# The begin of a decoder layer: x ahead of the constants, 512 value columns per token tile

### What does this kernel compute?

```python
def layer(x, ...):
    xn = rmsnorm(x, norm_mix_g)
    u, v, bg, cg, xin, ga, gb = jnp.split(xn @ w_in, IN_SPLITS, axis=-1)
    v = layernorm(v, ln_v_g, ln_v_b)
    y_a = chunk_spatial_gate(u, v, w_spatial, b_spatial)
    conv, conv_state = causal_dwconv(cg * xin, conv_prev, conv_w)
    y_b = bg * conv
    ...
```

### What was edited?

The sync engine loads the gains first, then x (the identity after the third chunk), and the other constants after x. The first two value slabs become one block of 512 columns, laid out so that each of four pieces has four k chunks; the GpSimd queue issues two pieces at once and two when chunks 1 and 4 of x have been scaled, and the third slab after chunk 8. TensorE multiplies 512 value columns for tiles 0 to 6 with each chunk of x, then 512 for tiles 7 and 8, then twice 256 for all tiles (pass s = 1, 2). The spatial weights and their mask are loaded later, in bf16, by the GpSimd queue.

```diff
 def pe_order():
     o = [("x", k) for k in range(KC)]
-    for s in range(4):
+    for s in range(3):
         for ti in range(9):
             if s or ti >= 7:
                 o.append(("v", s, ti))
...
-    o = [("c", i) for i in range(6)] + [("X", k) for k in range(KC)]
-    o += [("rc", 0), ("dg", 0), ("dgh",), ("rr",)]
+    o = [("c", i) for i in range(4)] + [("X", k) for k in range(KC)]
+    o += [("rc", 0), ("dg", 0), ("dgh",), ("c", 4), ("c", 5), ("rr",)]
...
-    o = [(("v", s), "w_vx", s, ("v", s, 8)) for s in range(4)]
+    o = [(("v", s), "w_vx", s, ("v", max(s - 1, 0), 8)) for s in range(4)]
...
         def _(e):
-            for dst, src in ((ident_f[:, :], ident[:, :]), (gn[:, :, :], gains[:, :, :]), (cw[:, :, :], cwt[:, :, :]),
-                             (wst, wsp[:, :, :, :]), (triu_m, triu[:, :]), (sconvT, sconv[:, :, :]),
-                             (bspb.rearrange("p g t -> p (g t)").unsqueeze(1), bsp[0:1, :].partition_broadcast(P))):
-                e.dma_start(out=dst, in_=src).then_inc(const_in, 16)
+            e.dma_start(out=gn[:, :, :], in_=gains[:, :, :]).then_inc(gn_in, 16)
             for k in range(KC):
+                if k == 3:
+                    e.dma_start(out=ident_f[:, :], in_=ident[:, :]).then_inc(ident_in, 16)
                 if k >= 3:
                     e.wait_ge(act_op, ACT["sq", 0, k - 3])
                     e.wait_ge(dve_op, DVE["X", k - 3])
                 e.dma_start(out=xs[k % 3], in_=xT[k, :, :]).then_inc(xs_in[k % 3], 16)
             e.dma_start(out=mst, in_=mem[:, :, :]).then_inc(mem_in, 16)
+            for dst, src in ((cw[:, :, :], cwt[:, :, :]), (sconvT, sconv[:, :, :]),
+                             (bspb.rearrange("p g t -> p (g t)").unsqueeze(1), bsp[0:1, :].partition_broadcast(P))):
+                e.dma_start(out=dst, in_=src).then_inc(const_in, 16)
...
         def _(e):
+
+            for i in range(4):
+                if i >= 2:
+                    e.wait_ge(dve_op, DVE["X", 3 * i - 5])
+                e.dma_start(out=wbuf[:, i // 2, (i % 2) * 2048:(i % 2) * 2048 + 2048],
+                            in_=W["w_vx"][i // 2, :, (i % 2) * 2048:(i % 2) * 2048 + 2048]).then_inc(v_in[i], 16)
+            e.wait_ge(dve_op, DVE["X", 8])
             loads = []
             for i, (name, w, row, last) in enumerate(slabs):
+                if i < 2:
+                    continue
...
+                if what == "w" and i == NB:
+                    e.dma_start(out=WsT, in_=wsp[:, :, :, :]).then_inc(wsp_in, 16)
+                    e.dma_start(out=triu_b, in_=triu[:, :]).then_inc(wsp_in, 16)
...
                     k = u[1]
-                    if k == 0:
-                        e.wait_ge(dve_op, DVE["c", 5])
-                    wb = slab(("v", 0))
+                    if k % 4 == 0:
+                        e.wait_ge(v_in[k // 4], 16)
+                    wb = wbuf[:, 0:2, :].rearrange("p a (k n) -> p (a k) n", n=512)
                     e.wait_ge(dve_op, DVE["X", k])
                     for ti in range(7):
-                        e.matmul(vb_of(0, ti)[:, 0:256], lhsT=X[:, k, ti * P:(ti + 1) * P], rhs=wb[:, k, :],
+                        e.matmul(vb_of(0, ti), lhsT=X[:, k, ti * P:(ti + 1) * P], rhs=wb[:, k, :],
                                  start=(k == 0), stop=(k == KC - 1))
...
                     s, ti = u[1], u[2]
-                    n = 9 * s + ti
-                    old = n - 7 if n < 13 else n - 6
-                    wb = slab(("v", s))
-                    e.wait_ge(act_op, ACT["vs", old // 9, old % 9])
+                    n = 256 if s else 512
+                    if s:
+                        wb = slab(("v", s + 1))
+                    e.wait_ge(act_op, ACT[v_bank_reader(v_number(s, ti))])
                     for k in range(KC):
-                        m = e.matmul(vb_of(s, ti)[:, 0:256], lhsT=X[:, k, ti * P:(ti + 1) * P], rhs=wb[:, k, :],
+                        m = e.matmul(vb_of(s, ti)[:, 0:n], lhsT=X[:, k, ti * P:(ti + 1) * P], rhs=wb[:, k, :],
                                      start=(k == 0), stop=(k == KC - 1))
...
                     s, ti = u[1], u[2]
                     e.wait_ge(pe_unit, PE["x", 15] if s == 0 and ti < 7 else PE["v", s, ti])
-                    e.activation(out=vraw[:, ti, s * 256:(s + 1) * 256], in_=vb_of(s, ti)[:, 0:256], func=AF.Copy,
+                    n = 256 if s else 512
+                    e.activation(out=vraw[:, ti, v_cols(s)], in_=vb_of(s, ti)[:, 0:n], func=AF.Copy,
                                  accum_out=vsum[:, ti, s:s + 1]).then_inc(act_op, 1)
```

More of the change, by code:

```diff
@@ L303, in build_program, with slab_in, v_number, v_bank_reader @@
     slab_at = {s[0]: i for i, s in enumerate(slabs)}
+    def slab_in(i):
+        return 16 * (i // NB + (0 if i % NB < 2 else 1))
+    def v_number(s, ti):
+        return ti - 7 if s == 0 else 2 + 9 * (s - 1) + ti
+    def v_bank_reader(n):
+        if n < 6:
+            return ("vs", 0, n)
+        m = n - 6
+        return ("vs", 0, 7 + m) if m < 2 else ("vs", 1 + (m - 2) // 9, (m - 2) % 9)
     sets = set_units()
@@ L332, in build_program @@
         pn = Mb[:, 8 * TO + NKV * 1024:8 * TO + NKV * 1024 + 2048].rearrange("p (t m) -> p t m", t=8)
-        wst = Mr[:, 0:1024].rearrange("p (a g t) -> p a g t", a=2, g=4)
-        triu_m = Mr[:, 1024:1152]
         Zr = sb("Z", [P, 8 * TO])
@@ L343, in build_program @@
         conv = Zr[:, 6438:8742].rearrange("p (a t) -> p a t", a=2)
-        junk = Zr[:, 8742:8998]
+        junk = Zr[:, 8704:9216]
         xs = [Zr[:, 5252 + 1156 * i:5252 + 1156 * i + TX] for i in range(3)]
@@ L373, in build_program @@
         pns = sb("pns", [P, 256], BF16)
+        triu_b = pns[:, 0:P]
         ident_f = sb("ident_f", [P, P])
@@ L385, in build_program @@
         mrt = st[:, 13:15]
-        vsum = st[:, 16:52].rearrange("p (i s) -> p i s", i=9)
-        vsq = st[:, 52:88].rearrange("p (i s) -> p i s", i=9)
+        vsum = st[:, 16:43].rearrange("p (i s) -> p i s", i=9)
+        vsq = st[:, 43:70].rearrange("p (i s) -> p i s", i=9)
         lnt = st[:, 88:160].rearrange("p (a i) -> p a i", a=8)
@@ L404, in build_program @@
         const_in, lnv_in, mem_in = sem("const_in"), sem("lnv_in"), sem("mem_in")
+        gn_in, ident_in, wsp_in = sem("gn_in"), sem("ident_in"), sem("wsp_in")
+        v_in = [sem("v_in%d" % i) for i in range(4)]
         w_in = [sem("w_in%d" % b) for b in range(NB)]
@@ L416, in vb_of, with v_cols @@
         def vb_of(s, ti):
-            u = 9 * s + ti
-            return vbank[u] if u < 7 else vbank[(u - 7) % 6]
+            return vbank[ti] if s == 0 and ti < 7 else vbank[v_number(s, ti) % 6]
+        def v_cols(s):
+            return slice(0, 512) if s == 0 else slice(256 + 256 * s, 512 + 256 * s)
         def acc_of(u):
@@ L488, in slab @@
                 i = slab_at[name]
-                e.wait_ge(w_in[i % NB], 16 * (i // NB + 1))
+                e.wait_ge(w_in[i % NB], slab_in(i))
                 return wbuf[:, i % NB, :].rearrange("p (k n) -> p k n", k=nk)
@@ L500, in take_set @@
                 else:
-                    e.wait_ge(act_op, ACT["vs", 3, 8])
+                    e.wait_ge(act_op, ACT["vs", 2, 8])
                 return acc[n % 2]
@@ L822, in _ @@
                         e.wait_ge(act_op, ACT[u] - 2)
-                    e.activation(out=junk, in_=vb_of(s, ti)[:, 0:256], func=AF.Square,
+                    n = 256 if s else 512
+                    e.activation(out=junk[:, 0:n], in_=vb_of(s, ti)[:, 0:n], func=AF.Square,
                                  accum_out=vsq[:, ti, s:s + 1]).then_inc(act_op, 1)
@@ L842, in _ @@
                     c = u[1]
+                    if c == 0:
+                        e.wait_ge(const_in, 48)
                     if c:
@@ L939, in _ @@
                     if u[1] == 0:
-                        e.wait_ge(const_in, 16 * 7)
-                        e.tensor_copy(out=ident_b[:, :], in_=ident_f[:, :]).then_inc(dve_op, 1)
[L942 to L949, removed]
+                        e.memset(ones_b[:, :], 1.0).then_inc(dve_op, 1)
+                    elif u[1] == 1:
+                        e.memset(epsc, EPS).then_inc(dve_op, 1)
+                    elif u[1] == 2:
+                        e.memset(epsx, 512.0 * EPS).then_inc(dve_op, 1)
+                    elif u[1] == 3:
+                        e.memset(ones_f[:, :], 1.0).then_inc(dve_op, 1)
+                    elif u[1] == 4:
+                        e.tensor_copy(out=ident_b[:, :], in_=ident_f[:, :]).then_inc(dve_op, 1)
                     else:
+                        e.wait_ge(wsp_in, 32)
                         e.tensor_tensor(out=WsT.rearrange("p a g t -> p (a g) t"),
-                                        in0=wst.rearrange("p a g t -> p (a g) t"),
-                                        in1=triu_m.unsqueeze(1).to_broadcast([P, 8, P]), op=ALU.mult).then_inc(dve_op, 1)
+                                        in0=WsT.rearrange("p a g t -> p (a g) t"),
```

(12 more changed lines are left out.)

### What did one profiled run look like?

One profiled execution on the slowest core, in us unless ns is written; L12 is line 12 of the kernel. 1 busy time (PEld: TensorE's weight loads), 2 busy tenths in 40 slices (PEclk: granted clock), 3 DMA queues, 4 the chain that ended last, 5 costly groups with the idle time before them and its releaser, 6 DMA issues.

```text
span 2478.2 us, 34897 instructions; the slowest of 8 cores (2448.6 to 2478.2 us)
## 1 busy us (share of the span) xinstructions
PE 2275.2 (92%) x15390; PEld 1402.1 (57%) x15390; DVE 638.3 (26%) x612; ACT 336.0 (14%) x522; POOL 146.2 (6%) x280
## 2 busy tenths in 40 slices
PE   3989999988999989968898899999999999999994
PEld 2755555555555556645554456666666666666662
DVE  1064333222222221114243621111111111111114
ACT  2520001200011112211111411000100010001110
POOL 0000000000000000012112100000000000000000
PEclk8899999999999999988998999999999999999997
DMA  8533333356555493558867634444444444444423
GB/s 204 121 60 68 61 60 71 60 101 109 90 90 90 90 240 71 97 101 139 143 116 133 108 69 69 68 68 69 68 68 68 68 69 69 68 68 68 68 52 153
DMA packets 50979, 226.32 MB, mean 91 GB/s; under 512 B 6032, under 2 KB 8592, under 8 KB 31760
## 3 DMA queue, kind: packets, MB, share of 16 engines
q0 software_dynamic: 39744, 188.76, 45.5%
q1 hardware_dynamic: 11088, 35.34, 4.3%
HBM read 400.63 MB, written 12.20 MB: 167 GB/s over the span
## 4 chain that ended last, share of the span: by engine, by line
PE 83%; DMA 8%; DVE 5%; issue 2%; ACT 2%; SPq 0%; POOL 0%; DVEq 0%; ACTq 0%; POOLq 0%
PE accA L508 39%; PE accB L508 38%; DMA wbuf<-w_ga 3%; DMA Z<-xT 2%; DMA M<-cv 1%; PE accA L540 1%; PE accB L540 1%; DVE Z L1071 1%; DMA M<-ck 1%; DMA wbuf<-w_mix 1%; DVE BIG L1258 1%; PE accA L735 1%; PE accB L735 0%; DVE BIG L1087 0%; DVE M L1014 0%
## 5 line engine op out<-in xcount | busy, mean ns | idle before, releaser
L508 PE MATMUL accA<-M,wbuf 128*128 128x384 bf16 x2208 | 373.2, 328 | 15.0 <-DMA wbuf<-w_mix 8.8
L508 PE MATMUL accB<-M,wbuf 128*128 128x384 bf16 x2208 | 372.9, 328 | 12.5 <-ACT S L901 10.5
L508 PE MATMUL accA<-BIG,wbuf 128*128 128x384 bf16 (+1 forms) x1920 | 337.9, 336 | 31.1 <-DMA wbuf<-w_ga 25.7
L508 PE MATMUL accA<-Z,wbuf 128*128 128x384 bf16 x1968 | 336.0, 332 | 1.4 <-DVE M L1184 1.4
L508 PE MATMUL accB<-BIG,wbuf 128*128 128x384 bf16 (+1 forms) x1920 | 322.6, 326 | 5.5 <-DVE BIG L1087 5.5
L508 PE MATMUL accB<-Z,wbuf 128*128 128x384 bf16 x1872 | 313.1, 328 | 0.7 <-DVE M L1184 0.7
L508 PEld LDWEIGHTS accA<-M,wbuf 128*128 128x128 bf16 x2208 | 214.2, 98 | 156.0 <-issue 19.7
L508 PEld LDWEIGHTS accB<-M,wbuf 128*128 128x128 bf16 x2208 | 214.1, 98 | 153.3 <-issue 16.6
L508 PEld LDWEIGHTS accA<-BIG,wbuf 128*128 128x128 bf16 x1920 | 191.6, 100 | 169.7 <-issue 50.5
L508 PEld LDWEIGHTS accA<-Z,wbuf 128*128 128x128 bf16 x1968 | 194.9, 99 | 134.2 <-issue 11.9
L508 PEld LDWEIGHTS accB<-BIG,wbuf 128*128 128x128 bf16 x1920 | 187.3, 98 | 132.8 <-issue 6.1
(11 more groups left out here) (203 smaller groups left out, 1204.7 us busy)
## 6 DMA issues: line engine op xcount, KB each, us to landing
wbuf<-w_up POOLq DMA_DIRECT2D x32, 1024.0 KB, 9.4
wbuf<-w_down POOLq DMA_DIRECT2D x32, 1024.0 KB, 9.3
M<-ck POOLq DMA_DIRECT2D x64, 256.0 KB, 10.0
M<-cv POOLq DMA_DIRECT2D x64, 256.0 KB, 9.1
Z<-xT SPq DMA_DIRECT2D x16, 577.0 KB, 6.1
BIG<-xT SPq DMA_DIRECT2D x16, 576.0 KB, 31.1
y<-BIG SPq DMA_DIRECT2D x16, 576.0 KB, 4.7
wbuf<-w_cx POOLq DMA_DIRECT2D x8, 1024.0 KB, 9.5
```

Source lines behind the costliest of these rows:

```text
L508: m = e.matmul(a[:, t, 0:w], lhsT=wb[:, k0 + k, col:col + P], rhs=src[:, k0 + k, t * NW:t * NW + w], start=(k == 0), stop=(k == nk - 1))
```

### What were the times without the change?

| | |
|---|---|
| median of 3 runs | 2475.53 us (2475.0 to 2812.74) |
| the profiled execution: time | 2479.72 us |
| its span on the slowest core | 2478.2 us (all cores: 2448.6 to 2478.2) |
| TensorE busy | 2275.2 us, 92% of the span |
| VectorE busy | 638.3 us, 26% |
| ScalarE busy | 336.0 us, 14% |
| chain that ended last | TensorE 83%, DMA 8%, VectorE 5% |
| mean granted TensorE clock on that core | 0.96 |

### Faster or slower?

Run time went down by 0.88%.

The changed kernel took 2454.14 us in the median of 4 runs (2450.83 to 2454.51); the kernel before took 2475.53 us in the runs behind the prediction, so 21.4 us less. The ratio of the times is 0.9912, 95% interval [0.9888, 0.9936]: faster, and within 2%. Comparisons leave out runs in which one die ran disturbed. The forecast was 2459.5 us, 16 us less than before; the time lies inside its range, in its lower part.

A forecast was written before the change was run, and what follows sets the result against it. Transfers bound the start, then TensorE alone sets the pace after x until the value products end. Terms -12.2 - 4.5 + 0.5 = -16 us gave 2459.5 us, range 2452 to 2468.

The forecast's parts named there:

- longer copies of 512 columns by ScalarE: Value products: ScalarE's longer evictions of 512 columns give back about 0.5 us of the gain.
- TensorE has room under the loading of x: Loading of x: 512 columns take 3.25 us a chunk at the lower clock, 52 us for 16; fits with little slack.
- The way in which the change would have gained nothing: Pieces share x's queues; TensorE starts near 20 us, needs 3.9 us a chunk; x stage ends 11 to 12 us later: 2476 us.
- seven units of 1.75 us: Value products after x: 29 units of 256 columns become the work of 22; seven leave the path, 12.2 us less.
- x ends 4 to 5 us earlier: Loading of x: at 231 GB/s x ends near 64 us, 4 to 5 us earlier; 4.5 us in the sum.
- bytes set the end of x: Before the last chunk, x (9.2 MB) and four pieces (4.2 MB) need 58 us at 231 GB/s, plus some third slab and start.
- the later stages: After the value products: later stages just move forward, with no term of their own in the sum.

### Why was the prediction right in its mechanism and short in its sum?

The main cause of the gain is that the value products were moved under the loading of x. With the widening to 512 columns alone, all loads as before, the value products ended 13.1 us earlier (113.1 against 126.2 us, mean of the cores) and the kernel ran at 0.9943 of its time before, about 14 us less. The second cause is that the constants no longer land ahead of x: with this alone the value products ended 8.2 us earlier and the ratio was 0.9969, about 7.7 us less. The two ratios multiply to 0.9912, the measured ratio of the change. Loading the value slabs in pieces among the chunks brought nothing by that point: with the whole new order and 256 columns the value products ended at 118.3 us, with the constants moved alone at 118.0 us.

**The step that failed is the size of the sum.** The forecast added -12.2 us (seven units of 256 columns, 1.75 us each, leave the path after x), -4.5 us (x ends earlier) and +0.5 us (longer copies of 512 columns by ScalarE): 16 us less. By the end of the value products the change was 18.6 us ahead, and 20.3 us in a second profiled execution. The first term measured 14.3 and 14.6 us: it was priced at TensorE's high clock alone, and the change of the clock in that stage, 2.1 to 2.4 us, was put at nothing. The second measured 5.0 and 6.3 us, the third 0.7 and 0.6 us. The whole time fell by 21.4 us (ratio 0.9912); measured again it was 2448.34 us, below the forecast range of 2452 to 2468 us (ratio 0.9908). Both 95% intervals reach up to about the forecast's ratio of 0.9935, so it is the times of the stages, more than the whole time, that show the sum to be short.

**Right: TensorE has room under the loading of x.** The forecast took 3.25 us a chunk at the lower clock and concluded that 512 columns fit. In the changed kernel a chunk took 3.25 us where the granted clock was low and 1.76 us where it was high, and TensorE waited for x and the first piece all the same. Its waits in the first 110 us, on the slowest core (total us, times, longest), first before the change:

```profile
PE accA L529 <- DVE BIG L957: 43.6, 8, 32.4
```

and after it:

```profile
PE accA L562 <- DVE BIG L996: 18.4, 6, 7.7
PE accA L562 <- DMA wbuf<-w_vx: 13.8, 1, 13.8
```

The way in which the change would have gained nothing (TensorE starting near 20 us and needing 3.9 us a chunk) did not come about: it started at 13.3 us, mean of the cores. Even in the kernel that has the widening without the early start it kept up with x.

**Mis-sized: seven units of 1.75 us.** The sum said 12.2 us for the products that leave the path after x, taken at the high clock. The stretch after x, from the first value product to the last, shrank from 55.2 to 40.9 us, by 14.3 us. The other 2.1 us are the clock: the time at its low level in this stage fell from 4.75 to 0.54 us, mean of the cores, and at half the clock 4.2 us cost 2.1 us. On cores that spent none of the stage at the low level it took 52.9 us with 256 columns (four cores of the kernel with the constants moved alone) and 40.6 us with 512 (seven cores of the changed kernel): 12.3 us, the forecast's term. Before, TensorE came out of the loading of x at the low level and the first value products ran at it; the same 6 us in both kernels (length, busy times, granted clock, DMA share, GB/s), first before the change:

```profile
72.00:78.00 6.00, 5.14 (x25) 3.59 (x26) 1.71 (x3) 5.81 (x32) 0.00 (x0) 0.50 0.83 289
```

and after it:

```profile
72.00:78.00 6.00, 6.00 (x38) 3.50 (x36) 0.00 (x0) 6.00 (x22) 1.11 (x3) 1.00 0.25 97
```

0.50 is 1.2 GHz, 1.00 is 2.4 GHz. Before, each core spent 3.9 to 5.6 us of the value stage at the low level; with the change seven of eight cores spent none, and in the second execution of the change all eight. On the two cores shown TensorE had been busier just before: 8.33 of 10 us in 60 to 70 us, against 6.74. The Trainium skill, in "TensorE: Matmul & The Clock Gate", Part 1 (the HAM clock gate), says that the default state of the clock is the low one and that activity releases it; these two stretches agree, with 0.50 after a stretch of waits and 1.00 after a denser one. But which part of the change raises the clock is not shown. With the widening alone TensorE was busy for 5.4 to 7.1 of the last 10 us before the value stage, about as before the change (4.7 to 7.4), and six of eight cores spent none of the stage at the low level. With the constants moved alone (256 columns, 5.8 to 7.0 us) it was four of eight. The rows for this term were in the profile before the change, where 48 value matmuls of 256 columns took 8.11 us right after x and 5.24 us later (start us, duration us, what ended last):

```profile
72.86 8.11 PE accA L540 x48
80.97 5.24 PE accB L540 x48
```

**Mis-sized: x ends 4 to 5 us earlier.** The step divided bytes by 231 GB/s, the rate of the later chunks. With the constants moved alone, 1.0 MB that no longer lands first brought the last chunk 6.9 us forward (67.7 to 60.8 us), which is about 150 GB/s. The constants were under way from 1 to 30 us (VectorE waited for the last of them until 29.95 us), and in the first 20 us of that only 136 GB/s were written. The packets of these 20 us, first before the change:

```profile
DMA packets 827, 2.71 MB, mean 136 GB/s; under 512 B 327, under 2 KB 455, under 8 KB 566
```

and with the constants moved alone:

```profile
DMA packets 723, 3.26 MB, mean 163 GB/s; under 512 B 192, under 2 KB 192, under 8 KB 508
```

At 136 GB/s, 1.04 MB is an estimated 7.6 us, at 231 GB/s 4.5 us; the measured 6.9 us lies near the first. Priced with the rate of the stretch that loses the bytes, the term would have come nearer. Whether the small packets or the staging of x, which could not begin, made that stretch slow was not separated. In the change itself, x ended 5.0 us earlier in one profiled execution and 6.3 us in the other; after it, the first value product came 3.9 to 4.0 us after the last chunk's scaling instead of 3.3, close to the 0.5 us that the forecast put down for ScalarE's longer copies.

**Right in kind: bytes set the end of x.** With the third slab held until the last chunk, x ended 7.8 us earlier still, but the value products then waited 7.4 us for that slab on the slowest core and ended at 106.4 instead of 107.6 us, and the whole time did not clearly change.

**Settled in part: the later stages.** The forecast let them just move forward. By the end of the value products the mean of the cores was 18.6 us ahead, at the end of the kernel 23.1 us. The other kernels, but for the one with the whole new order and 256 columns (two of its cores ran at a clock of 0.81), also gained 2.6 to 5.7 us after that point against the same single execution of the kernel before, the widening alone (13.1 and then 16.6 us) as well as the constants alone (8.2 and then 10.9 us). That points to this one execution having been long in its later stages rather than to the change. The times of the other executions bear this out: in the 23 of them that the comparisons on two chips use, the kernel before had a mean span of its cores of 2458.4 us (2455.2 to 2461.2), in the profiled one 2462.2 us, 3.8 us more. This is most of the 4.5 us; why that execution was longer, and the rest, stay open.

### What carries over to other kernels?

Where an engine waits for transfers, work that needs only what has already arrived can be moved under the wait; what it is worth is the time that it took afterwards. Here a higher clock at the begin of the next stage came on top, 2.1 us: look at the clock of the rows that a term is priced from, and of those that it will leave. Order the first transfers by who waits for them: small constants that nothing needs yet, put ahead of the main input, cost here more than their share of the later rate, 6.9 us where that rate gives 4.5. Holding a load back gains little where its reader comes to wait for it, as the third slab's did.

### What did the runs show of the hardware that was not expected?

- A granted clock between the two usual levels: in one execution of the kernel with the new order and 256 columns, two cores of a die were granted 0.81 from about 70 to 277 us, but for 6.8 us at 0.50, and 48 value matmuls took 6.48 us instead of 5.24. Their value products took 64 and 65 us against 54.3 us on the other six cores. Core 2 of the same die at that time (length, busy times, granted clock, DMA share, GB/s):

```profile
70.00:120.00 50.00, 48.81 (x433) 42.51 (x431) 2.79 (x6) 23.94 (x111) 2.14 (x5) 1.00 0.45 72
```

  The Trainium skill, in "TensorE: Matmul & The Clock Gate", Part 1, describes a peak-current limiter with a clock of 13/16 that takes the whole die. 13/16 is the 0.81 seen here; the trace differs in that cores 2 and 3 of the die were not at 0.81 while cores 0 and 1 were, and were at it themselves only from 2370 us on. In the six other profiled executions, with all eight cores at work, every core was granted 0.50 or 1.00 and nothing between.
- Chunks of x come unevenly: in the changed kernel TensorE waited 6.4 and 7.7 us for single chunks between chunks that came 1.5 us apart, though the mean pace from the first to the last was (62.7 - 7.4) / 15 = 3.7 us.
